# One-hots by eight small VectorE instructions, with the weight multiplied in the same step

## The chip, the cores and the metric

The kernel runs on one core of one Trainium2 chip. The metric is the device time of one execution in microseconds; lower is better.

## The reference, cut to what matters

The program is one inference step of one decoder layer: 1024 prompt tokens and 64 sample tokens, 1024 channels. After attention and a gated delta rule comes a retrieval of experts (PEER), the part that the change touches. Each of 8 heads chooses 16 experts of 16384 for each token; an expert is a pair of keys (e1, e2), each 0 to 127:

```python
expert = e1 * N_KEYS + e2                       # N_KEYS = 128
gate = jax.nn.softmax(sc, axis=-1)
act = jax.nn.gelu(jnp.einsum('td,thkd->thk', xb, u_tab[expert]))
return jnp.einsum('thk,thkd->td', gate * act, v_tab[expert])
```

So each token has 128 slots (8 heads x 16). Every slot needs one dot product of the token with a row of `u_tab`, and adds a row of `v_tab` with the weight gate x act.

## The kernel before, in words

Tokens lie in nine tiles of 128 (tile 0 holds the 64 sample tokens). In the first half of the kernel the mixer runs, with the first choices of experts and the dots of tiles 0 to 3 between its steps; the second half, `expert_half`, is what matters here. Each engine has its own program; the lines of the profile's kernel are given as L with a number.

**Dots and sums.** GpSimd gathers rows by indirect DMA into a ring of eight (L362). VectorE takes one dot product of 128 tokens with their rows per instruction (L424). Later, for tiles 7, 8 and 0, VectorE adds gathered rows of `v_tab` with their weights (L2337).

**The dense path.** For the six tiles 1 to 6 (`DENSE`) the rows of `v_tab` aren't gathered. The weights of a token are spread into a 128 x 128 matrix over (e2, e1), and the whole table then passes through TensorE: 128 blocks of 128 experts, once for tiles 1 to 3 and once for 4 to 6 (`v_block`, L2074). The spreading goes by groups of four tokens, 32 groups to a tile, 192 in all:

- TensorE transposes a tile's weights and key numbers (`slots_T`), ScalarE copies them to `eT` (L2180): three rows of facts, weight, e1 and e2, with the 128 slots on the partitions and the tokens along the columns.
- VectorE makes the one-hots of four tokens, for both keys, in one instruction (`onehots`, L2348): 128 partitions x 1024 columns, comparing a number that is repeated over 128 columns with `iota`, which counts 0 to 127. The result lies in `ab`, a ring of four groups. It first waits for the product of the group four back.
- ScalarE multiplies the second key's one-hot of each token by its weight, four instructions of 128 x 128 in place (`weigh`, L2188), and tells TensorE by `bt_ready`.
- TensorE waits for `a_ready` (VectorE) and `bt_ready` (ScalarE), and multiplies, per token, the weighted one-hot by the other (`spread`, L2058), four products into one PSUM bank.
- ScalarE copies the bank to a stage (L2196); when 32 tokens are together it issues the spill to DRAM (L2200).

**The order.** Steps t run over lines of eight gathers each. 96 groups (tiles 1 to 3) lie in steps 0 to 8, before any table block; 32 groups each in steps 17 to 28, 33 to 44 and 49 to 56, between the first 128 table blocks (steps 10 to 59). On VectorE a step is: eight dots, one-hots spread between them from the third dot on, then a third of a choice of experts for a later tile. At steps 16, 32 and 48 VectorE normalises a tile's tokens (L418), which TensorE transposes and uses for queries (L2041). The first table block waits until the first three tiles are spilled. The loads of table blocks are issued by SyncE.

Of the kernel before, what the change touches and what calls it, by code (L numbers as in the profile page):

```python
# [7 lines left out]
ALU = mybir.AluOpType  # L8
ACT = mybir.ActivationFunctionType
AXX = mybir.AxisListType.X  # L10

P = 128
# [157 lines left out]
def groups_at(t):  # L170
    at = 0
    for n, lo, hi in W_STEPS:
        r = share(n, (lo, hi), t)
        if len(r):
            return range(at + r.start, at + r.stop)
        at += n
    return range(0)
# [123 lines left out]
def layer(nc, sems, a, out, h_rows, spill, relaid):  # L301
    with ExitStack() as ctx:
        def sb(name, shape, dt=F32):
            return ctx.enter_context(nc.sbuf_tensor(name, shape, dt))

        def sem(name):
            return sems.enter_context(nc.semaphore(name))
# [23 lines left out]
        iota = sb("iota128", [P, P])  # L331
# [12 lines left out]
        names = ("k_in keysT_ps keysT_sb prms c_ready idx_ready dots_done sm_ps sm_sb").split()  # L344
        s = {n: sem(n) for n in names}
# [24 lines left out]
        def act_rms(act, i):  # L370
            act.wait_ge(c_in[i % 3], 16 * (i // 3 + 1))
            nc.scalar.activation(cT[:, :, :].rearrange("p k t -> p (k t)"), c[:, i % 3, :], ACT.Square, accum_out=pst[:, 0:1])
            act.drain()
            nc.scalar.activation(pst[:, 1:2], pst[:, 0:1], ACT.Sqrt, scale=1.0 / D, bias=eps[:, :]).then_inc(s["prms"], 1)
# [4 lines left out]
        def act_tokens_T(act, i, b, bank_of):  # L379
            act.wait_ge(s["sm_ps"], JOBS["cT", i, b] + 1)  # L380
            nc.scalar.activation(cT[:, 4 * b:4 * b + 4, :], four(bank_of("cT", i, b)), ACT.Copy).then_inc(s["sm_sb"], 1)
# [1444 lines left out]
        def expert_half(ctx):  # L1826
            def sb(name, shape, dt=F32):
                return ctx.enter_context(nc.sbuf_tensor(name, shape, dt))
# [3 lines left out]
            eT = sb("slot_rows", [P, 3, P])  # L1832
# [9 lines left out]
            ab = late[:, 8 * D:12 * D].rearrange("p (g f q t) -> p g f q t", g=4, f=2, q=4)  # L1842
# [38 lines left out]
            def pp_of(n):  # L1881
# [1 line left out]

            LATE = KD + 6

            names = ("gate_exp gelu_done w_ready a_ready bt_ready vb_used vacc_free hs_in late_in acc_done "
                     "gate_rms en_ready sum_ready rms2 y_ready y_out").split()
            s.update({n: sem("peer_" + n) for n in names})
            wq_in = [sem(f"wq_in{b}") for b in range(2)]
# [133 lines left out]
            def _(pe):  # L2023
                t_ = nc.tensor

                def small(*name):
                    n = JOBS[name]
                    pe.wait_ge(s["sm_sb"], n - 7 if n < JOBS_B else n - 1)
                    return small_bank(n)
# [23 lines left out]
                def spread(g):  # L2053
                    dst = small("G", g)
                    pe.wait_ge(s["a_ready"], g + 1)
                    pe.wait_ge(s["bt_ready"], g + 1)
                    for q in range(4):
                        m = t_.matmul(dst[:, q * P:(q + 1) * P], ab[:, g % 4, 1, q, :], ab[:, g % 4, 0, q, :], start=True, stop=True)  # L2058
                    m.then_inc(s["sm_ps"], 1)
# [52 lines left out]
                for t in range(END):  # L2112
# [21 lines left out]
                    if t == FOLD_AT:  # L2134
                        pe.wait_ge(s["acc_done"], 3)
                        for b in range(2):
                            m = t_.matmul(small("fold", b)[0:NS, :], fold[:, :], h0[:, b * 512:(b + 1) * 512], start=True, stop=True)
# [7 lines left out]
            def _(act):  # L2145
                ac = nc.scalar
# [4 lines left out]
                def in_psum(*name):  # L2151
                    act.wait_ge(s["sm_ps"], JOBS[name] + 1)
                    return small(*name)
# [14 lines left out]
                def weights(i):  # L2168
                    act.wait_ge(s["dots_done"], i + 1)
                    if i == EARLY - 1:  # L2170
                        ac.activation(dots[:, 0, 0:HALF], dots[:, 0, 0:HALF], ACT.Gelu)
                        ac.activation(dots[:, 1:EARLY, :], dots[:, 1:EARLY, :], ACT.Gelu).then_inc(s["gelu_done"], 1)
                    else:
                        ac.activation(dots[:, i, :], dots[:, i, :], ACT.Gelu).then_inc(s["gelu_done"], 1)
# [5 lines left out]
                    ac.activation(eT[:, :, :], src[:, 0:3 * P].rearrange("p (f t) -> p f t", f=3), ACT.Copy).then_inc(s["sm_sb"], 1)  # L2180
                    act.drain()

                def weigh(g):
                    act.wait_ge(s["a_ready"], g + 1)
                    b = ab[:, g % 4, 1, :, :]
                    at = 4 * (g % 32)
                    for q in range(4):
                        m = ac.activation(b[:, q, :], b[:, q, :], ACT.Copy, scale=eT[:, 0, at + q:at + q + 1])  # L2188
                    m.then_inc(s["bt_ready"], 1)

                def spread(g):
                    src = in_psum("G", g)
                    n, at = divmod(4 * g, PIECE)
                    if at == 0 and n >= 2:
                        act.wait_ge(spilled[n % 2], 16 * (n // 2))
                    ac.activation(stages[n % 2][:, :, at:at + 4, :].rearrange("p k q r -> p q k r"),  # L2196
                                  src[:, :].rearrange("p (q k r) -> p q k r", q=4, r=EB), ACT.Copy).then_inc(s["sm_sb"], 1)
                    if at + 4 == PIECE:
                        act.wait_ge(s["sm_sb"], JOBS["G", g] + 1)
                        act.dma_start(spill[n], stages[n % 2].rearrange("p k t r -> p (k t r)")).then_inc(spilled[n % 2], 16)  # L2200
# [54 lines left out]
                for t in range(END):  # L2255
                    ask, gs_ = Q_AT.get(t), groups_at(t)
                    if t in WEIGHTS_AT:
                        weights(WEIGHTS_AT[t])
                    if t in C_AT:
                        act_rms(act, C_AT[t])  # L2260
                        if taken < made:
                            spread(taken)
                            taken += 1
                        act_tokens_T(act, C_AT[t], 0, small)
                        act_tokens_T(act, C_AT[t], 1, small)
                    for n, g in enumerate(gs_):
                        if g % 32 == 0:
                            if taken < made:
                                spread(taken)
                                taken += 1  # L2270
                            slots_T(1 + g // 32)
                        weigh(g)
                        made += 1
                        if taken < g:
                            spread(taken)
                            taken += 1
                        if ask and n == 0:
                            queries(*ask)
                        if ask and n == 1:
                            act_scores(act, *ask, small)  # L2280
                    if taken < made and not len(groups_at(t + 1)):
                        spread(taken)
                        taken += 1
                    if ask and len(gs_) < 1:
                        queries(*ask)
                    if ask and len(gs_) < 2:
                        act_scores(act, *ask, small)
                    if t in SOFT_AT:
                        soft(SOFT_AT[t])
                    if t == FOLD_AT:  # L2290
                        for b in range(2):
                            src = in_psum("fold", b)
                            ac.activation(h0[0:NS, b * 512:(b + 1) * 512], src[0:NS, :], ACT.Copy).then_inc(s["sm_sb"], 1)
                        act.drain()
                    for n in gates_in(t, 0):
                        gate_rms(n)
                    for n in gates_in(t, 1):
                        gate_T(n)
                    for n in gates_in(t, 2):
                        gate_products(n)  # L2300
                    for n in gates_in(t, 3):
                        last_rms(n)

            @block.vector
            def _(dve):
                v = nc.vector
# [35 lines left out]
                def onehots(g):  # L2342
                    if g % 32 == 0:
                        dve.wait_ge(s["sm_sb"], JOBS["eT", 1 + g // 32] + 1)
                    if g >= 4:
                        dve.wait_ge(s["sm_ps"], JOBS["G", g - 4] + 1)
                    at = 4 * (g % 32)
                    v.tensor_tensor(ab[:, g % 4, :, :, :],  # L2348
                                    eT[:, 1:3, at:at + 4].rearrange("p f (q o) -> p f q o", o=1).to_broadcast([P, 2, 4, P]),
                                    iota[:, :].rearrange("p (f q t) -> p f q t", f=1, q=1).to_broadcast([P, 2, 4, P]),  # L2350
                                    ALU.is_equal).then_inc(s["a_ready"], 1)

                def add_dense(grp):
                    dve.wait_ge(s["vb_used"], NK * (grp + 1))
# [39 lines left out]
                for t in range(END):  # L2394
                    if t < TAIL:
                        p, j = LINE[t]
# [81 lines left out]
```

## Time and profile before

| | us |
|---|---|
| median of three runs | 4112.62 (4111.65 to 4116.72) |
| span of the profiled execution | 4110.2 |
| TensorE busy | 3328.9 |
| VectorE busy | 2918.2 |
| GpSimd busy | 1912.2 |
| ScalarE busy | 1013.7 |

A busy share is a mean over stages: the mixer up to about 1885 us, then the dense path with its four stretches of one-hots (the first begins at 1899.7 us, the last ends at 3012), then the sums of tiles 7, 8 and 0 beside the second pass of the table. Durations of neighbouring VectorE instructions overlap, so the distance from start to start is what an instruction takes from the engine.

### The profile page before, as it was taken

The page shows a single profiled execution, that of the slowest core. Times are in us where ns is not written, and L with a number is a line of the kernel's source. Part 1 is how long each engine was busy: PE and PEld are TensorE (multiplying, and loading weights), DVE is VectorE, ACT ScalarE, POOL GpSimd, SP SyncE. Part 2 cuts the span into 40 slices and gives each one's busy share as a digit, 9 for nine tenths or more (in the row PEclk, how much of TensorE's full clock was granted, in tenths as well). Part 3 has the DMA queues.
Part 4 walks back from the last instruction along what each step waited for, and adds up shares of the span by engine and source line. Part 5 has one row for each costly group of instructions (what it writes and reads, how often), then busy time and mean ns, then how long its engine had stood idle before and what let it go on. Part 6 is the DMA issues. An engine that isn't in the chain of part 4 may idle for free.

```text
span 4110.2 us, 44988 instructions
## 1 busy us (share of the span) xinstructions
PE 3328.9 (81%) x16154; PEld 2636.1 (64%) x16154; DVE 2918.2 (71%) x5957; ACT 1013.7 (25%) x2464; POOL 1912.2 (47%) x1503
## 2 busy tenths in 40 slices
PE   5668998888887777674558999998993999889967
PEld 3557887787776767564446776766872667556633
DVE  0422276979898679878997986986987466774784
ACT  1114242333323232324740221221310110000013
POOL 3100003333445645575556765754665455553561
PEclk9668999999998888887889999999996999999988
DMA  6742438676877987898889999998999799998993
GB/s 171 239 137 100 164 133 309 246 307 245 335 258 282 363 321 269 303 352 343 294 308 370 373 397 356 394 377 324 384 372 397 268 367 380 397 398 328 397 359 129
DMA packets 433624, 1258.20 MB, mean 306 GB/s; under 512 B 61271, under 2 KB 178551, under 8 KB 405738
## 3 DMA queue, kind: packets, MB, share of 16 engines
q0 software_dynamic: 209232, 762.41, 49.6%
q1 hardware_dynamic: 209786, 421.53, 28.5%
q10 hardware_dynamic: 14384, 71.40, 4.4%
q8 instruction: 128, 2.10, 0.2%
q14 instruction: 94, 0.77, 0.1%
HBM read 1194.11 MB, written 86.15 MB: 311 GB/s over the span
## 4 chain that ended last, share of the span: by engine, by line
PE 26%; DMA 16%; DVE 8%; SPq 2%; ACT 1%; POOL 1%; issue 1%; DVEq 0%; ACTq 0%; POOLq 0%
PE pbank L2074 17%; DMA v_blocks<-in_peer_v_dram 8%; DMA g_ffn_sb<-in_peer_v_dram 4%; DMA expert_rows<-in_peer_v_dram,slot_data 3%; PE pbank L2103 3%; DVE expert_rows L424 3%; DVE late_sb L2348 2%; PE pbank L2041 2%; PE pbank L2058 2%; DVE late_sb L2337 2%; POOL expert_rows L362 1%; DMA expert_rows<-in_peer_u_dram,slot_data 1%; PE pbank L2109 1%; SPq L1962 1%; SPq L1948 0%
## 5 line engine op out<-in xcount | busy, mean ns | idle before, releaser
L362 POOL DMA_INDIRECT expert_rows<-in_peer_u_dram,slot_data x1088 | 1522.3, 1399 | 1759.2 <-DVE slot_data L424 1004.6
L424 DVE CUSTOM_DVE_ANT_0 expert_rows<-expert_rows,c_three 128x1024 f32<-128x1024 f32 x1088 | 1287.9, 1223 | 247.8 <-DMA expert_rows<-in_peer_u_dram,slot_data 236.4
L2074 PE MATMUL pbank<-v_blocks,w_chunks 128*128 128x512 f32 x2112 | 964.9, 613 | 140.4 <-DMA w_chunks<-spread_weights 63.6
L2074 PEld LDWEIGHTS pbank<-v_blocks,w_chunks 128*128 128x128 f32 x2112 | 645.6, 310 | 407.6 <-issue 182.3
L2337 DVE SCALAR_TENSOR_TENSOR late_sb<-expert_rows,slot_data,late_sb 128x1024 f32<-128x1024 f32 x320 | 411.9, 1287 | 131.5 <-DMA expert_rows<-in_peer_v_dram,slot_data 124.3
L362 POOL DMA_INDIRECT expert_rows<-in_peer_v_dram,slot_data x320 | 337.9, 1056 | 270.2 <-DVE late_sb L2337 227.9
L2058 PE MATMUL pbank<-late_sb 128*128 128x128 f32 x1536 | 221.5, 295 | 106.6 <-ACT late_sb L2188 102.9
L2348 DVE TENSOR_TENSOR late_sb<-slot_rows,iota 128x1024 f32<-128x1024 f32 x192 | 229.9, 1224 | 101.6 <-ACT slot_rows L2180 71.5
L2058 PEld LDWEIGHTS pbank<-late_sb 128*128 128x128 f32 x1536 | 205.7, 206 | 146.2 <-issue 137.9
L2188 ACT ACTIVATE late_sb<-late_sb,slot_rows 128x128 f32<-128x128 f32 x768 | 243.7, 392 | 96.4 <-DVE late_sb L2348 89.3
L992 PE MATMUL mbank<-cT_sb,w_ring 128*128 128x128 f32 x1536 | 188.4, 287 | 31.9 <-DMA w_ring<-relaid_weights 31.9
L992 PEld LDWEIGHTS mbank<-cT_sb,w_ring 128*128 128x128 f32 x1536 | 186.1, 203 | 32.7 <-issue 32.7
L900 PE MATMUL mbank<-aT_sb,w_ring 128*128 128x128 f32 x1536 | 186.1, 281 | 6.3 <-DMA w_ring<-relaid_weights 4.0
L900 PEld LDWEIGHTS mbank<-aT_sb,w_ring 128*128 128x128 f32 x1536 | 182.0, 198 | 6.9 <-DMA w_ring<-relaid_weights 4.2
L1127 PE MATMUL mbank<-att_pT,att_sc 128*128 128x128 f32 (+1 forms) x672 | 132.7, 280 | 7.8 <-ACT att_pT L1435 7.3
L1115 PEld LDWEIGHTS mbank<-att_sc,att_pT 128*128 128x128 f32 (+1 forms) x672 | 90.8, 214 | 71.8 <-DVE att_pT L1687 50.4
L1115 PE MATMUL mbank<-att_sc,att_pT 128*128 128x128 f32 (+1 forms) x672 | 94.3, 301 | 46.6 <-DVE att_pT L1687 43.0
L1128 PE MATMUL mbank<-att_sc,att_pT 128*128 128x128 f32 (+1 forms) x672 | 131.2, 278 | 0.0
L1446 ACT ACTIVATE att_sc<-mbank 128x512 f32<-128x512 f32 (+1 forms) x168 | 85.0, 591 | 138.7 <-PE mbank L1128 138.7
L2074 PE MATMUL pbank<-v_blocks,keysT_sb 128*128 128x512 f32 x240 | 109.6, 618 | 6.7 <-DMA v_blocks<-in_peer_v_dram 6.7
L1687 DVE TENSOR_TENSOR att_pT<-dn_rows,m_level 128x1024 f32<-128x1024 f32 (+1 forms) x59 | 70.6, 1196 | 62.0 <-PE mbank L1115 61.3
L1560 DVE SCALAR_TENSOR_TENSOR cacc_sb<-cin_sb,conv_w_sb,cacc_sb 128x128 f32<-128x128 f32 (+1 forms) x324 | 89.8, 340 | 31.7 <-ACT cacc_sb L1317 28.1
(425 smaller groups left out, 4836.9 us busy)
## 6 DMA issues: line engine op xcount, KB each, us to landing
w_ring<-relaid_weights SPq DMA_DIRECT2D x168, 1024.0 KB, 8.0
v_blocks<-in_peer_v_dram SPq DMA_DIRECT2D x196, 512.0 KB, 13.4
w_chunks<-spread_weights SPq DMA_DIRECT2D x54, 768.0 KB, 24.2
spread_weights<-weight_stage ACTq DMA_DIRECT2D x12, 2048.0 KB, 10.0
spread_weights<-late_sb ACTq DMA_DIRECT2D x12, 2048.0 KB, 10.9
late_sb<-relaid_weights ACTq DMA_DIRECT2D x20, 1024.0 KB, 8.9
expert_rows<-in_peer_u_dram,slot_data POOLq DMA_INDIRECT x1088, 9.2
w_ring<-in_w_in_dram SPq DMA_DIRECT2D x9, 1024.0 KB, 9.1
```

Source lines behind the costliest of these rows:

```text
L362: nc.gpsimd.indirect_dma_start(rows[:, n % RING, :], None, u_tab if kind == "u" else v_tab, bass.IndirectOffsetOnAxis(ap=idx[:, at:at + 1] ...
L424: nc.vector.tensor_tensor_reduce(out=rows[:, n % RING, :], in0=rows[:, n % RING, :], in1=c[:, i % 3, :], scale=1.0, scalar=0.0, op0=ALU.mu ...
L900: m = t.matmul(bank[6 + b % 2][:, c * P:(c + 1) * P], w[:, k, (n % 2) * P:(n % 2 + 1) * P], aT[:, k, :], start=(k == 0), stop=(k == KD - 1))
L992: m = t.matmul(dst[:, r * P:(r + 1) * P], w[:, k, (r % 2) * P:(r % 2 + 1) * P], cT[:, k, :], start=(k == 0), stop=(k == KD - 1))
L1115: m = t.matmul(bank[hh // 4][0:r, (hh % 4) * P:(hh % 4) * P + r], bt[0:r, hh, 0:r], rhs, start=False, stop=(hh % 4 == 3))
L1127: t.matmul(bank[b][0:r, o:o + r], xx[0:r, hh, 1, 0:r], t1[0:r, hh, 0:r], start=True, stop=True)
L1128: m = t.matmul(bank[b][0:r, o + P:o + P + r], t1[0:r, hh, 0:r], xx[0:r, hh, 1, 0:r], start=True, stop=True)
L2058: m = t_.matmul(dst[:, q * P:(q + 1) * P], ab[:, g % 4, 1, q, :], ab[:, g % 4, 0, q, :], start=True, stop=True)
L2074: m = t_.matmul(bank[2 * i + b][:, :], w[:, i * P:(i + 1) * P, r], block[:, b * 512:(b + 1) * 512], start=(e == 0), stop=(e == NK - 1))
L2188: m = ac.activation(b[:, q, :], b[:, q, :], ACT.Copy, scale=eT[:, 0, at + q:at + q + 1])
L2337: v.scalar_tensor_tensor(h, rows[:, n % RING, :], dots[:, i, k:k + 1], h, ALU.mult, ALU.add).then_inc(used[n % RING], 1)
L2348: v.tensor_tensor(ab[:, g % 4, :, :, :], eT[:, 1:3, at:at + 4].rearrange("p f (q o) -> p f q o", o=1).to_broadcast([P, 2, 4, P]), iota[:, ...
```

## The change

In `onehots` the single comparison over 1024 columns is replaced by eight scalar instructions of 128 columns, two per token. The key number is now a scalar read from `eT`, one value per partition, and `iota` is the only tensor that is read. For the second key the weight is a second scalar, and the product is made in the same instruction. The scaling on ScalarE, its semaphore and TensorE's wait for it go.

```diff
-            names = ("gate_exp gelu_done w_ready a_ready bt_ready vb_used vacc_free hs_in late_in acc_done "
+            names = ("gate_exp gelu_done w_ready a_ready vb_used vacc_free hs_in late_in acc_done "
@@ TensorE, spread(g)
                     pe.wait_ge(s["a_ready"], g + 1)
-                    pe.wait_ge(s["bt_ready"], g + 1)
@@ ScalarE
-                def weigh(g):
-                    act.wait_ge(s["a_ready"], g + 1)
-                    b = ab[:, g % 4, 1, :, :]
-                    at = 4 * (g % 32)
-                    for q in range(4):
-                        m = ac.activation(b[:, q, :], b[:, q, :], ACT.Copy, scale=eT[:, 0, at + q:at + q + 1])
-                    m.then_inc(s["bt_ready"], 1)
-
...
-                        weigh(g)
                         made += 1
@@ VectorE, onehots(g)
                     at = 4 * (g % 32)
-                    v.tensor_tensor(ab[:, g % 4, :, :, :],
-                                    eT[:, 1:3, at:at + 4].rearrange("p f (q o) -> p f q o", o=1).to_broadcast([P, 2, 4, P]),
-                                    iota[:, :].rearrange("p (f q t) -> p f q t", f=1, q=1).to_broadcast([P, 2, 4, P]),
-                                    ALU.is_equal).then_inc(s["a_ready"], 1)
+                    for q in range(4):
+                        v.tensor_scalar(ab[:, g % 4, 0, q, :], iota[:, :], eT[:, 1, at + q:at + q + 1], None, ALU.is_equal)
+                        m = v.tensor_scalar(ab[:, g % 4, 1, q, :], iota[:, :], eT[:, 2, at + q:at + q + 1],
+                                            eT[:, 0, at + q:at + q + 1], ALU.is_equal, ALU.mult)
+                    m.then_inc(s["a_ready"], 1)
```

## Rows read from the trace of the kernel before

**Rows 1.** The page: busy us, share of the span and instructions.

```profile
PE 3328.9 (81%) x16154; PEld 2636.1 (64%) x16154; DVE 2918.2 (71%) x5957; ACT 1013.7 (25%) x2464; POOL 1912.2 (47%) x1503
```

**Rows 2.** Busy us by stretch: length, PE, PEld, DVE, ACT, POOL (instructions), clock, DMA.

```profile
1899.70:2111.00 211.30, 120.53 (x757) 106.29 (x758) 208.16 (x327) 159.91 (x473) 118.30 (x70) 0.85 0.83 299
...
2231.00:2348.00 117.00, 108.51 (x428) 83.61 (x429) 90.94 (x175) 26.82 (x73) 76.22 (x52) 0.94 0.98 365
...
2869.00:3017.00 148.00, 144.76 (x612) 114.01 (x611) 135.75 (x271) 55.38 (x158) 94.82 (x61) 0.99 0.95 356
```

**Rows 3.** Waits from 1899 to 2130 us: total, times, longest.

```profile
PE pbank L2058 <- ACT late_sb L2188: 99.7, 78, 14.2
POOL expert_rows L362 <- DVE slot_data L424: 96.0, 55, 6.0
...
DVE expert_rows L424 <- DMA expert_rows<-in_peer_u_dram,slot_data: 1.9, 1, 1.9
```

**Rows 4.** The chain that ended last, in the first stage: start, us, what.

```profile
1904.33 1.14 DVE expert_rows L424
1905.47 1.14 DVE late_sb L2348
```

**Rows 5.** The page's groups: one-hots (VectorE) and scaling (ScalarE).

```profile
L2348 DVE TENSOR_TENSOR late_sb<-slot_rows,iota 128x1024 f32<-128x1024 f32 x192 | 229.9, 1224 | 101.6 <-ACT slot_rows L2180 71.5
...
L2188 ACT ACTIVATE late_sb<-late_sb,slot_rows 128x128 f32<-128x128 f32 x768 | 243.7, 392 | 96.4 <-DVE late_sb L2348 89.3
```

**Rows 6.** Timeline at the end of the first stage: start, us, instruction.

```profile
2109.75 1.23 DVE L2348 TENSOR_TENSOR late_sb<-slot_rows,iota 128x1024 f32<-128x1024 f32 x1
...
2115.32 0.33 ACTq L2200 DMA_DIRECT2D spread_weights<-late_sb  x1
```

**Rows 7.** The chain that ended last, where it passes from VectorE to TensorE.

```profile
2230.45 1.30 DVE c_three L418
2231.80 1.98 PE pbank L402 x8
```

**Rows 8.** Timeline and one line's durations (min/median/max): small VectorE instructions elsewhere.

```profile
177.64 0.29 DVE L1768 TENSOR_SCALAR expert_rows<-expert_rows,sums 128x128 f32<-128x128 f32 x1 [11.17 <-PE mbank L1185]
177.84 0.28 DVE L1769 TENSOR_TENSOR dn_vb<-mbank,m_pair_diag 128x128 f32<-128x128 f32 x1
178.04 0.28 DVE L1768 TENSOR_SCALAR expert_rows<-expert_rows,sums 128x128 f32<-128x128 f32 x1
...
101.40 0.74 DVE L1558 TENSOR_SCALAR cacc_sb<-cin_sb,conv_w_sb 128x64 f32<-128x64 f32 x4 [73.00 <-ACT cin_sb L1365]
...
L1558 DVE TENSOR_SCALAR cacc_sb<-cin_sb,conv_w_sb x12: 249/251/405, 101.4 to 108.9; 128x64 f32<-128x64 f32 x12
...
1047.20 2.35 DVE L1560 SCALAR_TENSOR_TENSOR cacc_sb<-cin_sb,conv_w_sb,cacc_sb 128x128 f32<-128x128 f32 x8
...
2125.46 0.18 DVE L473 TENSOR_SCALAR best_ab<-best_idx 128x32 uint32<-128x32 uint32 x1
2125.55 0.18 DVE L474 TENSOR_SCALAR best_ab<-best_idx 128x32 uint32<-128x32 uint32 x1
```

**Rows 9.** Waits from 2130 to 3060 us: total, times, longest.

```profile
DVE late_sb L2348 <- ACT slot_rows L2180: 70.3, 3, 27.9
...
PE pbank L2074 <- DMA v_blocks<-in_peer_v_dram: 42.7, 10, 6.3
...
DVE late_sb L2348 <- PE pbank L2058: 29.2, 9, 5.7
```

**Rows 10.** Timeline: two scalar instructions of 1024 columns and the gathers beside them.

```profile
3132.76 1.14 POOL L362 DMA_INDIRECT expert_rows<-in_peer_u_dram,slot_data  x1 [0.30 <-issue]
...
3133.03 0.75 DVE L2373 TENSOR_SCALAR late_sb<-weight_stage,gate_stats 128x1024 f32<-128x1024 f32 x1
...
4007.00 1.07 POOL L362 DMA_INDIRECT expert_rows<-in_peer_v_dram,slot_data  x1 [0.30 <-issue]
...
4007.60 0.99 DVE L2373 TENSOR_SCALAR v_blocks<-weight_stage,gate_stats 128x1024 f32<-128x1024 f32 x1
```

## The prediction

> **What bounds the kernel now.** I read the page's busy shares first [rows 1]: no engine is busy throughout, so the answer has to be found by stage. The one-hots run from 1899.7 to 3012 us, so I asked for the busy time of each engine in the stretches between [rows 2]. In the first, 1899.7 to 2111 us, VectorE is busy for 208.16 of 211.30 us while TensorE has 120.53, ScalarE 159.91 and GpSimd 118.30. VectorE sets the pace there. In the two later stretches shown it is the other way round: TensorE has 108.51 of 117 and 144.76 of 148 us, VectorE 90.94 and 135.75.
>
> The waits of the first stage agree [rows 3]. GpSimd waits 96.0 us for VectorE's dot products, TensorE waits 99.7 us for ScalarE's scaling, but VectorE waits for a gathered row once, 1.9 us, and never for TensorE. So the 99.7 us is idle time of an engine that is not late; ScalarE's step stands in the way only between two engines that both have time. The chain of waits says it directly [rows 4]: a dot, then one-hots, 1.14 us each, and so on in turn. The reader should take 1.14 us and not the 1224 ns duration [rows 5] as the price of a one-hot instruction: consecutive instructions overlap by some 0.08 us, and what counts is start to start.
>
> At the end of the stage TensorE and ScalarE are a little behind [rows 6]: the last one-hot instruction starts at 2109.75 us (and ends near 2111), and the last spill is issued at 2115.32. But VectorE goes on with dots, and at 2230.45 us TensorE is waiting for VectorE's normalised tokens before it can start the next queries [rows 7]. The end of the first stage therefore passes on through VectorE, not through the spill.
>
> **The change, part by part.** Removed from ScalarE: four scalings per group of four tokens, 768 in all, 392 ns each, 243.7 us busy [rows 5]. With them goes the wait for the scaled one-hots ahead of TensorE's product. In the first stage this shortens the way from a finished one-hot to its product by 1.28 us (four scalings), but it is beside VectorE's work, which is the longer. At the stage's end the spill could leave about 2 us earlier; the row at 2230 says that TensorE would only wait longer for VectorE. I count zero. If VectorE were not the bound, these 2 us would be the gain. Nothing is moved past another queue entry: on ScalarE the copy out of PSUM and the spill's issue follow as before; the wait of VectorE for the product four groups back stays and has never held it in the first stage.
>
> Added on VectorE: 8 instructions of 128x128 in place of one of 128x1024, in 192 groups. Half of them have one scalar read from memory, half have two. The price of the first kind has a row: the state's scaling of the same shape with one such scalar starts at 177.64, the next instruction at 177.84, the next at 178.04 [rows 8]. Neighbouring starts there are 0.19 to 0.20 us, so I take 0.195. It fits the form: a scalar instruction over 1024 columns takes 0.75 us [rows 10] against 0.29 over 128, so 0.51 ns a column, half of the two-tensor form's 1.05 ns (1.22 against 0.28). The halved rate is spent on what every instruction costs: of 0.195 us only 0.065 are columns. Four in a row with 64 columns, where nothing else stands between, take 0.74 us with 251 ns for the last, (0.74 - 0.25) / 3 = 0.163 us start to start [rows 8]; 64 more columns make 0.196. Two rows, one price.
>
> The second kind, two scalars, is in no row. Lower end: the second scalar is free, 0.195. Upper end: it costs what one scalar adds to the two-tensor form, eight of which take 2.35 us, 0.29 each, against 0.20 without a scalar [rows 8]; that makes 0.195 + 0.09 = 0.285. I take 0.21, near the lower end, since the nearest row is the same operation on the same shape, and the second comparison-and-product rides in the same pass over the columns. A group then costs 4 x 0.195 + 4 x 0.21 = 1.62 us against 1.14: 0.48 us more (0.42 to 0.78).
>
> First stage, 96 groups (three tiles of 32), none of it hidden: 96 x 0.48 = 46 us (40 to 75).
>
> The other 96 groups lie in three sets of 32, where TensorE is the bound. Each adds 32 x 0.48 = 15 us to VectorE. What hides it: VectorE waits 70.3 us for the three refills of the slot rows (it reaches each set ahead of TensorE) and 29.2 us for products [rows 9]. The tightest is the last set, 12 us of VectorE idle in 148 [rows 2]; 15 us against 12 leaves 3, and VectorE leads the product by up to four groups. I count zero, bound 5. Without that cover it would be another 46.
>
> Beside GpSimd: scalar instructions of this form can collide with a gather's issue. Rows show it twice [rows 10]: a 128x1024 scalar instruction that began 0.27 us into a gather took 0.75 us as elsewhere, one that began 0.60 us into one took 0.99. So a stall of 0.24 us for some. The first stage has 70 gathers: 0 to 17 us. With scalar instructions on VectorE for 60% of the stage (155 of 258 us) and one of two shown hit, 70 x 0.6 x 0.24 / 2 = 5 us. GpSimd itself has room: 118 of 211 us busy.
>
> Sum: span 4110.2 + 46 + 5 = 4161.2. The median of the runs is 2.4 us above the span of the profiled execution, so 4163.6, say 4164.
>
> **The rivals.**
>
> (a) The delay is partly given back. From 2130 to 3060 us TensorE waits 42.7 us for table blocks, at a DMA share near 1 [rows 2, 9]. A slower VectorE spreads its gathers, and blocks could land earlier. For: the transfers share engines. Against: the bytes are the same, and VectorE's runs ahead of each set, when it gathers fastest, remain. Half of 42.7 us gives 4164 - 21 = 4143.
>
> (b) The lock at full price. A gather's issue and a scalar instruction exclude each other for whole instructions: about one wait of up to 1 us for each of the 70 gathers, half of that on average and the other end all of it: 35 to 70 us in place of 5, 4194 to 4229. Against it: the 0.75 us row, which began inside a gather and lost nothing. The Trainium skill's page "SBUF — State Buffer", section "Who interferes with whom", states this rule: a VectorE instruction in a two-port mode and a GpSimd instruction share a port pair, and the second to issue blocks until the first is done. By that rule the 0.75 us row should have been longer; the 0.99 us row agrees with a wait.
>
> (c) The other side: not slower. The scalar reads could overlap in a run of like instructions. Two without a scalar from memory start 0.09 us apart over 32 columns [rows 8]; 96 more columns at 0.51 ns make 0.14, and 8 x 0.14 = 1.12 us against 1.14. The first stage is then even: 4112.6 - 2 = 4111. It decides below 0.142 us an instruction, and pays over 0.2% only below 0.132 (96 x 8 x 0.011 = 8 us). Against it: the run of four at 0.163 with half the columns.
>
> (d) Two dear scalars: at 1.92 us a group, 75 us, with the stalls 4193.
>
> **How the numbers follow.** Forecast (4150 to 4180) 0.60; (a) 0.14; (b) 0.07; (d) 0.13; (c) 0.06, of which 0.02 gain more than 0.2%. A difference of 0.2%, about 8 us, is what a measurement of this kernel can tell from none. So slower 0.94, same 0.04, faster 0.02. The range runs from 4135, which holds most of (a), to 4205, which holds (d) and the lower part of (b); some 0.15 stay outside.
>
> **What would show it.** Right: from the first one-hot to the last of the 96th group some 260 us instead of 211, VectorE near 98% busy in it; 1536 scalar instructions with starts 0.195 to 0.21 apart; ScalarE's busy time 244 us less; the waits for slot rows down from 70 to about 40 us. From the third set on everything should stand some 50 us later and no more. Wrong: starts near 0.14 (c) or 0.24 (d); scalar instructions of 0.5 to 1 us in number (b); the delay at the end of the third set well under that at the end of the first stage (a); TensorE waiting for VectorE in the later sets, which I priced at nothing.

## The result, and the profile after

The changed kernel takes 4158.39 us in the median of four runs (4152.73 to 4164.59), the kernel before 4112.68: ratio 1.0111, 95% interval 1.0095 to 1.0128. It is slower, 46 us of 4113. The prediction said 4164, in 4135 to 4205. The time was met by a sum in which one term was too small and another, on the other side, was missing; the experiments below take them apart.

The page of the changed kernel: busy us and share of each engine, then the groups of the new instructions (the first kind reads one scalar from memory, the second two) and the gathers.

```profile
PE 3365.7 (81%) x16154; PEld 2671.8 (64%) x16154; DVE 3047.6 (73%) x7301; ACT 798.0 (19%) x1696; POOL 1784.8 (43%) x1503
...
L362 POOL DMA_INDIRECT expert_rows<-in_peer_u_dram,slot_data x1088 | 1396.9, 1284 | 1940.2 <-DVE slot_data L424 1195.0
...
L2339 DVE TENSOR_SCALAR late_sb<-iota,slot_rows 128x128 f32<-128x128 f32 x768 | 222.2, 290 | 57.0 <-ACT slot_rows L2179 57.0
L2340 DVE TENSOR_SCALAR late_sb<-iota,slot_rows 128x128 f32<-128x128 f32 x768 | 259.4, 338 | 0.0
```

Against [rows 1] ScalarE has 216 us less (243.7 us of scaling are gone, what it still does takes a little longer) and VectorE 129 us more. GpSimd has 127 us less, though it issues the same gathers; that was not forecast.

The changed kernel by stretch (length, then busy us of TensorE, weight loads, VectorE, ScalarE and GpSimd with their instructions, the granted clock, DMA share and GB/s): the first stage and the last set.

```profile
1893.30:2167.00 273.70, 160.52 (x766) 145.29 (x766) 271.88 (x995) 57.14 (x96) 73.39 (x70) 0.63 0.66 234
2912.00:3072.00 160.00, 154.10 (x642) 120.29 (x643) 157.24 (x495) 21.52 (x37) 76.32 (x61) 0.98 0.95 350
```

These answer to [rows 2]. The first stage is 274 us long in place of 211, with VectorE still busy throughout (271.88 of 273.70) and ScalarE's 159.91 us down to 57.14. In the last set VectorE now stands at 157.24 of 160, where it had 135.75 of 148: there it has become a second bound beside TensorE.

The waits of the changed kernel, total, times and longest: two of the first stage (1895 to 2170 us).

```profile
POOL expert_rows L362 <- DVE slot_data L424: 195.0, 53, 8.4
...
PE pbank L2057 <- DVE late_sb L2340: 120.9, 59, 13.7
```

And three of the stretch from 2130 to 3060 us.

```profile
DVE late_sb L2339 <- ACT slot_rows L2179: 56.7, 3, 24.9
PE pbank L2073 <- DMA v_blocks<-in_peer_v_dram: 33.8, 9, 7.5
DVE expert_rows L424 <- DMA expert_rows<-in_peer_u_dram,slot_data: 20.4, 36, 1.9
```

TensorE's 99.7 us of waiting for ScalarE in the first stage [rows 3] did not go away. It waits 120.9 us for VectorE instead. This is what an idle time is worth whose engine is not late: it changes its name. In the later stretch VectorE waits less for slot rows (56.7 against 70.3; some 40 were forecast) and no longer for products (29.2 before, [rows 9]), and TensorE waits 33.8 us for table blocks against 42.7. In the last set TensorE now waits for VectorE, which the prediction priced at nothing (from 2911 to 3137 us):

```profile
PE pbank L2057 <- DVE late_sb L2340: 6.2, 2, 3.6
```

The timeline of the changed kernel between two dots (start, us, instruction): one group of eight, with a gather beside it.

```profile
1901.72 0.28 DVE L2339 TENSOR_SCALAR late_sb<-iota,slot_rows 128x128 f32<-128x128 f32 x1
1901.92 0.34 DVE L2340 TENSOR_SCALAR late_sb<-iota,slot_rows 128x128 f32<-128x128 f32 x1
...
1902.08 1.00 POOL L362 DMA_INDIRECT expert_rows<-in_peer_u_dram,slot_data  x1 [7.38 <-DVE slot_data L424]
1902.18 0.28 DVE L2339 TENSOR_SCALAR late_sb<-iota,slot_rows 128x128 f32<-128x128 f32 x1
1902.37 0.34 DVE L2340 TENSOR_SCALAR late_sb<-iota,slot_rows 128x128 f32<-128x128 f32 x1
...
1903.53 1.22 DVE L424 CUSTOM_DVE_ANT_0 expert_rows<-expert_rows,c_three 128x1024 f32<-128x1024 f32 x1
```

Read the starts, not the durations. From one scalar to the next instruction it is 0.19 to 0.20 us, from two scalars 0.26. Four pairs take 1903.53 - 1901.72 = 1.81 us; the single instruction took 1.14 [rows 4]. So a group costs 0.67 us more, and 96 groups 64 us. The gather runs in the midst of them, takes hardly longer than the 0.94 us of the shortest ones, and the starts keep their distance; in the whole stage no new instruction is followed by the next new one later than 0.34 us after its start.

Where the time went, by marks that both kernels have: ScalarE's copies of the slot rows for tiles 4, 5 and 6 (the starts of the three later sets), and VectorE's first addition of the dense sums. The kernel before:

```profile
2256.01 0.49 ACT L2180 ACTIVATE slot_rows<-pbank 128x384 f32<-128x384 f32 x1 [10.15 <-PE pbank L2050]
...
2557.35 0.49 ACT L2180 ACTIVATE slot_rows<-pbank 128x384 f32<-128x384 f32 x1 [10.15 <-PE pbank L2050]
...
2869.19 0.49 ACT L2180 ACTIVATE slot_rows<-pbank 128x384 f32<-128x384 f32 x1 [10.15 <-PE pbank L2050]
...
3086.23 3.68 DVE L2358 TENSOR_TENSOR weight_stage<-weight_stage,pbank 128x512 f32<-128x512 f32 x6
```

The changed kernel:

```profile
2312.80 0.49 ACT L2179 ACTIVATE slot_rows<-pbank 128x384 f32<-128x384 f32 x1 [10.15 <-PE pbank L2050]
...
2615.98 0.49 ACT L2179 ACTIVATE slot_rows<-pbank 128x384 f32<-128x384 f32 x1 [10.15 <-PE pbank L2050]
...
2911.76 0.49 ACT L2179 ACTIVATE slot_rows<-pbank 128x384 f32<-128x384 f32 x1 [10.15 <-PE pbank L2050]
...
3136.66 3.67 DVE L2349 TENSOR_TENSOR weight_stage<-weight_stage,pbank 128x512 f32<-128x512 f32 x6
```

The very first copy, for tile 1, stands at 1888.19 us before and at 1881.76 after; the code ahead of it is the same, and over the traces below it lies between 1882 and 1897. So lengths between marks are compared, not positions:

| stretch | before | after | difference |
|---|---|---|---|
| first copy to copy for tile 4 (first stage) | 367.8 | 431.0 | +63.2 |
| tile 4 to tile 6 (first two later sets) | 613.2 | 599.0 | -14.2 |
| tile 6 to the addition (last set) | 217.0 | 224.9 | +7.9 |
| addition to the end of the span | 1024.0 | 1017.8 | -6.2 |

With the 6.4 us that the changed kernel is ahead at the first copy this makes 44.3 us, the difference of the spans. The first row is larger than forecast; the second and third were together forecast at nothing, bounded by 5, and the second is a gain. The last row has unchanged work; over the traces it lies between 1018 and 1026, so I read nothing into it. The first three can be judged by the traces below in which the stretch in question is as before: 366 to 371, 611 to 613 and 215 to 219 us. The gain of the second row lies between the copies for tiles 5 and 6 (311.8 us before, 295.8 after), not between those for tiles 4 and 5 (301.3 and 303.2).

### The profile page after: what moved, and what is told of

It reads as the page before. It is cut to its first block, busy times and chain, and to the rows that moved or that the text cites. A ratio compares the mean times of both kernels' runs of the same rounds, so it can differ in the third digit from the quotient of the medians.

```text
span 4154.5 us, 45564 instructions
## 1 busy us (share of the span) xinstructions
PE 3365.7 (81%) x16154; PEld 2671.8 (64%) x16154; DVE 3047.6 (73%) x7301; ACT 798.0 (19%) x1696; POOL 1784.8 (43%) x1503
## 4 chain that ended last, share of the span: by engine, by line
PE 23%; DMA 14%; DVE 14%; SPq 2%; POOL 1%; issue 1%; ACT 1%; DVEq 0%; ACTq 0%; POOLq 0%
PE pbank L2073 16%; DMA v_blocks<-in_peer_v_dram 8%; DVE expert_rows L424 4%; DVE late_sb L2340 3%; DMA expert_rows<-in_peer_v_dram,slot_data 3%; PE pbank L2102 3%; DVE late_sb L2339 2%; DMA g_ffn_sb<-in_peer_v_dram 2%; PE pbank L2041 2%; DVE late_sb L2327 2%; PE pbank L2057 1%; POOL expert_rows L362 1%; DMA expert_rows<-in_peer_u_dram,slot_data 1%; PE pbank L2108 1%; DMA sums<-in_peer_v_dram 1%
## 5 line engine op out<-in xcount | busy, mean ns | idle before, releaser
L362 POOL DMA_INDIRECT expert_rows<-in_peer_u_dram,slot_data x1088 | 1396.9, 1284 | 1940.2 <-DVE slot_data L424 1195.0
L2057 PE MATMUL pbank<-late_sb 128*128 128x128 f32 x1536 | 260.6, 332 | 131.8 <-DVE late_sb L2340 127.1
L2057 PEld LDWEIGHTS pbank<-late_sb 128*128 128x128 f32 x1536 | 243.9, 238 | 172.5 <-issue 125.9
L2339 DVE TENSOR_SCALAR late_sb<-iota,slot_rows 128x128 f32<-128x128 f32 x768 | 222.2, 290 | 57.0 <-ACT slot_rows L2179 57.0
L2340 DVE TENSOR_SCALAR late_sb<-iota,slot_rows 128x128 f32<-128x128 f32 x768 | 259.4, 338 | 0.0
L2187 ACT ACTIVATE late_sb<-pbank 128x512 f32<-128x512 f32 x96 | 57.4, 597 | 354.0 <-PE pbank L2057 354.0
L2187 ACT ACTIVATE weight_stage<-pbank 128x512 f32<-128x512 f32 x96 | 57.4, 597 | 317.2 <-PE pbank L2057 317.2
## 6 DMA issues: line engine op xcount, KB each, us to landing
w_ring<-relaid_weights SPq DMA_DIRECT2D x168, 1024.0 KB, 7.8
v_blocks<-in_peer_v_dram SPq DMA_DIRECT2D x196, 512.0 KB, 11.2
spread_weights<-weight_stage ACTq DMA_DIRECT2D x12, 2048.0 KB, 10.3
late_sb<-relaid_weights ACTq DMA_DIRECT2D x20, 1024.0 KB, 8.3
w_ring<-in_w_in_dram SPq DMA_DIRECT2D x9, 1024.0 KB, 8.6
```

The lines of the kernel that those rows point to most:

```text
L362: nc.gpsimd.indirect_dma_start(rows[:, n % RING, :], None, u_tab if kind == "u" else v_tab, bass.IndirectOffsetOnAxis(ap=idx[:, at:at + 1] ...
L2339: v.tensor_scalar(ab[:, g % 4, 0, q, :], iota[:, :], eT[:, 1, at + q:at + q + 1], None, ALU.is_equal)
L2340: m = v.tensor_scalar(ab[:, g % 4, 1, q, :], iota[:, :], eT[:, 2, at + q:at + q + 1], eT[:, 0, at + q:at + q + 1], ALU.is_equal, ALU.mult)
```

## The experiments

The times of each are compared with the kernel before in alternating runs on the same chip. The lengths between marks are of one profiled execution each. Four questions: what makes the second instruction dear, what ScalarE's scaling was worth, what the later sets do, and why they do it.

**One scalar for both keys.**

```diff
-                        m = v.tensor_scalar(ab[:, g % 4, 1, q, :], iota[:, :], eT[:, 2, at + q:at + q + 1],
-                                            eT[:, 0, at + q:at + q + 1], ALU.is_equal, ALU.mult)
+                        m = v.tensor_scalar(ab[:, g % 4, 1, q, :], iota[:, :], eT[:, 2, at + q:at + q + 1], None, ALU.is_equal)
```

> The changed kernel with the weight left out: both one-hots are comparisons with one scalar from memory, nothing is multiplied. Theory (the second scalar read costs 0.06 us, as the trace of the changed kernel suggests with 0.255 from its start to the next against 0.195): eight starts 0.195 us apart, 1.56 us a group in place of 1.81, first stage 24 us shorter than the changed kernel's, some 4134 us if the stage passes through to the end. Rival (the dearer instruction is dear for its product, or the end isn't set by VectorE in the first stage): starts or end as in the changed kernel, 4158 us.

Measured: 4143.86 us, ratio to the kernel before 1.0084 (1.0062 to 1.0107), between the two forecasts. The first stretch is 406.5 us, 24.5 less than in the changed kernel. The theory's 24 us are there in the stage. At the end less of it arrives (0.84% against 1.11%, 11 us, with intervals of 7 to 9 us either way): with a faster VectorE the two later sets take 608.2 us in place of 599.0. That would fit sets that answer to VectorE the wrong way round, but one trace does not show it: the next kernel, with the same pace of VectorE, has 601.8 us there.

**The product by a constant.**

```diff
-                                            eT[:, 0, at + q:at + q + 1], ALU.is_equal, ALU.mult)
+                                            1.0, ALU.is_equal, ALU.mult)
```

> The changed kernel with the second key's product by a constant 1.0 in place of the weight from memory (the weight is left out). If the 0.06 us of the second instruction are the second scalar's read: starts 0.195 us apart for both kinds. If they are the second operation: 0.255 us as in the changed kernel.

The durations (min/median/max ns) of the second key's instruction, first in the changed kernel:

```profile
L2340 DVE TENSOR_SCALAR late_sb<-iota,slot_rows x768: 327/335/498, 1893.5 to 3065.1; 128x128 f32<-128x128 f32 x192
```

with one scalar and no product:

```profile
L2340 DVE TENSOR_SCALAR late_sb<-iota,slot_rows x768: 266/275/419, 1906.6 to 3055.2; 128x128 f32<-128x128 f32 x192
```

and with the product by a constant:

```profile
L2340 DVE TENSOR_SCALAR late_sb<-iota,slot_rows x768: 266/274/419, 1908.6 to 3053.2; 128x128 f32<-128x128 f32 x192
```

The starts say the same: from an instruction for the second key to the next new one it is 0.26 us in the changed kernel and 0.20 in both of the others (medians over the first stage). So the second operation is free here, and the second scalar's read costs 0.06 us. This settles the term that no row of the kernel before held. The single execution with the constant took 4149.62 us.

**No scaling on ScalarE, one-hots as before.**

```diff
-                        weigh(g)
...
-                    pe.wait_ge(s["bt_ready"], g + 1)
```

> The kernel before with ScalarE's scaling and its semaphore taken away (the weight is left out), the one-hots as before. Theory (VectorE alone sets the first stage): nothing but about 2 us at the hand-over, which TensorE then waits for VectorE: 4111 to 4113 us, the first stage 211 us long. Rival (the 99.7 us that TensorE waited for the scaling lie in the path): at least 0.3 us a group, 30 us or more, 4083 us or less.

Measured: 4107.45 us against 4107.66, ratio 1.0003 (0.9987 to 1.0018). The first stage of this kernel by stretch, and its waits:

```profile
1901.50:2113.00 211.50, 126.90 (x774) 118.11 (x774) 209.53 (x332) 58.32 (x98) 119.55 (x70) 0.78 0.84 303
```

```profile
PE pbank L2057 <- DVE late_sb L2338: 95.3, 43, 12.9
```

VectorE needs its 211 us as before, and TensorE's 99.7 us are now 95.3 us of waiting for VectorE. Taking 244 us of work from ScalarE is worth nothing here. The half of the change that takes work away was beside the path, the half that adds work was on it.

**The change in the later sets alone, and in the first stage alone.** The edit makes `FUSED` a range of groups, `range(96, 192)` or `range(0, 96)`:

```diff
+                    if g in FUSED:
...
+                    else:
                         v.tensor_tensor(ab[:, g % 4, :, :, :],
...
@@ ScalarE
-                        weigh(g)
+                        if g not in FUSED:
+                            weigh(g)
```

> The first 96 groups as before (one comparison, ScalarE's scaling), the last 96 as in the change. Theory A (only the first stage costs, later sets are hidden): 4113 us. Rival B (a slower VectorE in the later sets spreads the gathers, and TensorE's table blocks come sooner; in the changed kernel the delay fell from 58.6 us at the third refill of slot rows to 42.6 us at the fourth): 4097 to 4105 us, below both kernels. Rival C (the later sets cost in part): 4118 to 4130 us.

> The first 96 groups as in the change, the last 96 as before. Theory A: all of the loss, 4158 us. Rival B (the later sets of the changed kernel gave back 10 to 16 us): 4168 to 4175 us. Rival C (the later sets cost): 4140 to 4150 us.

Measured: later sets alone 4103.31 us against 4107.66, ratio 0.9990 (0.9977 to 1.0003); first stage alone 4172.52 us, ratio 1.0167 (1.0148 to 1.0185). The first stage alone loses 65 us, more than the whole change. The later sets alone are no loss; their interval holds a small gain and also none. (4103.31 us lies in rival B's range, but that range was set against 4113, and the kernel before had 4107.66 beside it. Rival B's 58.6 and 42.6 us of delay stand at the copies for tiles 5 and 6.) By marks: with the change in the sets, tile 4 to tile 6 takes 601.8 us, and tile 6 to the addition 225.8; without it, behind a changed first stage, 611.4 and 216.0. So the first two sets give back about 10 us and the last takes as much; between the kernels before and after it was 14 and 8. By these marks, and by the 65 us, the forecast that the sets are hidden (theory A) does not hold; nor does rival B at its full size for all three sets. The next kernel puts the first two sets to the test by themselves.

**The change in the first two later sets alone**, `FUSED = range(96, 160)`:

> As the kernel before, but the 64 groups of the first two later sets (tiles 4 and 5) as in the change; first stage and last set as before. Rival B (the two sets give back 11 to 14 us from the third to the fifth refill of slot rows, and only the last set costs 8 to 9 us): 4107.7 - 12 = 4096 us, faster than both kernels. Theory A (later sets are hidden and the differences between the traces are noise): 4108 us.

Measured: 4096.17 us against 4107.18, ratio 0.9973 (0.9957 to 0.9988). This kernel leaves nothing out and is 11 us faster than the kernel before. Tile 4 to tile 6 is 601.5 us, and the last set, as before the change, 218.0.

**Why? VectorE slowed by work that does nothing**, in the same 64 groups of the kernel before (`SLOWED = range(96, 160)`). First the half for one key once more, then both keys (`0:2`, `1:3` and `[P, 2, 4, P]` in place of `0:1`, `1:2` and `[P, 1, 4, P]`):

```diff
+                    if g in SLOWED:
+                        for _ in range(1):
+                            v.tensor_tensor(ab[:, g % 4, 0:1, :, :],
+                                            eT[:, 1:2, at:at + 4].rearrange("p f (q o) -> p f q o", o=1).to_broadcast([P, 1, 4, P]),
+                                            iota[:, :].rearrange("p (f q t) -> p f q t", f=1, q=1).to_broadcast([P, 1, 4, P]),
+                                            ALU.is_equal)
+                            dve.drain()
                     v.tensor_tensor(ab[:, g % 4, :, :, :],
```

> As the kernel before, with VectorE slowed in the first two later sets by work that does nothing: half of the one-hot (512 columns) is made once more ahead of the whole, 0.6 us and a drain for each of 64 groups, about the 0.67 us that the change adds. If it is VectorE's later dots and gathers that let TensorE's table blocks land sooner: 11 to 14 us between the third and the fifth refill as with the small instructions, 4096 us. If it is what the small instructions leave to GpSimd (its gather takes 1.00 us beside them and 1.68 beside the two-tensor form): no gain or a loss, 4108 us or more.

> The same with the whole one-hot made twice, 1.14 us and a drain more for each of the 64 groups, 78 us in all against waits of VectorE of about 42 us for the two refills, some 20 us for products and 50 us for rows. If slowing VectorE helps until it becomes the bound: TensorE's waits for table blocks as low as in the half, but waits for one-hots in their place, 4098 to 4125 us. If slowing does nothing: 4108 us until the slack is used up, then the same loss.

Measured: half more 4094.65 us, ratio 0.9966 (0.9951 to 0.9980); twice 4125.73 us, ratio 1.0050 (1.0036 to 1.0064). In the traces the half adds 0.76 us a group from start to start, 49 us in 64 groups, and the whole 1.29 us, 83 us. So useless work of 49 us makes the kernel 13 us faster, about as much as the change in these sets does, with the old instruction and ScalarE's scaling in place. The gain comes with the delay; it needs neither the form of the instruction nor what the small instructions leave to GpSimd. The waits from 2130 to 3060 us with half more:

```profile
DVE expert_rows L425 <- DMA expert_rows<-in_peer_u_dram,slot_data: 31.4, 45, 2.6
...
PE pbank L403 <- DVE c_three L419: 22.1, 3, 13.9
PE pbank L2075 <- DMA v_blocks<-in_peer_v_dram: 18.8, 9, 3.6
```

and of those with the whole made twice, from 2180 to 3120 us:

```profile
PE pbank L2059 <- ACT late_sb L2189: 28.0, 14, 6.8
PE pbank L403 <- DVE c_three L419: 27.2, 3, 15.0
...
PE pbank L2075 <- DMA v_blocks<-in_peer_v_dram: 11.9, 5, 4.2
```

TensorE's wait for table blocks falls with VectorE's pace: 42.7 us [rows 9], 18.8, 11.9 (13.9 in the window of the other two). What rises is its wait for VectorE: for normalised tokens (10.6 us before, 22.1, 27.2) and at last for the weighted one-hots, which follow VectorE's (28.0). Of the three paces the middle one is best. I read it so: the useless work costs nothing as long as VectorE would have waited anyway, for slot rows, products and rows; it does its dots later, and so the gathers are spread. The waits agree with this; the spreading itself is put to the test next.

**Fewer rows under way**, with the one-hots as before:

```diff
                 pool.wait_ge(used[n % RING], n // RING)
+            if kind == "u" and p in PART_AT and 10 <= PART_AT[p] + k // STEP < 48:
+                pool.wait_ge(used[(n - 6) % RING], (n - 6) // RING + 1)
```

> The kernel before, one-hots and scaling as they were, but from step 10 to step 47 a gather waits until the dot six rows back is done (eight in the kernel before), so that at most six rows are under way. If it is gathers in bursts that hold up TensorE's table blocks: less waiting for blocks (42 us in the kernel before, 18 us with VectorE slowed) and 4092 to 4102 us without any work added. If it is VectorE's pace for another reason: 4108 us, or more where dots wait for rows.

> The same with five rows. A gather lands 9.2 us after its issue, so five rows allow a dot in 1.84 us, 15 us for a step's eight beside 3 us of one-hots: near the 18 us that TensorE takes for a step of the sets. Bursts as the cause: table blocks wait less still, but dots and one-hots come late where a step is short; 4090 to 4115 us. No bursts: 4108 us or more.

Measured: six 4133.87 us, ratio 1.0061 (1.0038 to 1.0083); five 4172.84, ratio 1.0155 (1.0131 to 1.0179). With six rows, waits from 2130 to 3060 us, and the page's row on the table blocks (us from issue to landing at the end):

```profile
DVE expert_rows L426 <- DMA expert_rows<-in_peer_u_dram,slot_data: 105.2, 86, 5.1
PE pbank L404 <- DVE c_three L420: 60.7, 3, 37.7
...
PE pbank L2076 <- DMA v_blocks<-in_peer_v_dram: 11.8, 3, 7.2
...
v_blocks<-in_peer_v_dram SPq DMA_DIRECT2D x196, 512.0 KB, 10.3
```

The first half of the mechanism holds: with fewer rows under way the blocks land in 10.3 us (13.4 in the kernel before, 11.2 in the changed one, 8.9 with five rows), and TensorE waits 11.8 us for them in place of 42.7. But VectorE then waits 105.2 us for rows (48.4 before) and is late with the tokens, 60.7 us against 10.6. The net is a loss, against a forecast of 4092 to 4102. The profiled execution with six rows is the fastest of its six, at 4116.96 us, so these waits don't account for all of it.

**Six rows in the steps of the two sets only** (17 to 28 and 33 to 44):

> The kernel before with at most six rows under way, but only in the steps of the first two later sets (17 to 28 and 33 to 44); in the steps between, where VectorE hurries to the next tile's normalised tokens, eight as before. With six rows from step 10 to 47 the table blocks landed sooner (waits 11.8 us in place of 42.7), but the normalised tokens came late (TensorE waited 60.7 us in place of 10.6). If both hold, in the sets alone the first gain stays and most of the loss goes: 4095 to 4105 us. If the loss comes from the sets' own steps: 4115 us or more.

Measured: 4107.32 us against 4110.90, ratio 0.9994 (0.9983 to 1.0006). No difference that counts, where 4095 to 4105 was forecast. The profiled execution is the fastest of its twelve, at 4099.35 us: in it tokens are 13.1 us late, the wait for blocks is 31.3 us, and tile 4 to tile 6 takes 601.8 us, as short as with the change. So the gain can occur with this limit, but the median doesn't have it, and one trace can't say why. A limit on rows is not the same as a slower VectorE.

## Why the prediction was right, and where it was wrong

**The bound and the sign: right.** That VectorE alone sets the first stage, that its loss passes on through VectorE and not through the spill, and that ScalarE's scaling and TensorE's 99.7 us are worth nothing, is shown by the kernel without scaling (ratio 1.0003) and by the one with the change in the first stage alone (+65 us); in the changed kernel TensorE still waits for the first normalised tokens after the stage, 8.4 us (10.6 before). Counting start to start in place of durations was right: by durations the eight instructions would be 4 x 0.274 + 4 x 0.335 = 2.44 us, by starts 1.81.

**The first kind of instruction: right**, 0.195 us, from a row of another line.

**The second kind: mis-sized.** I took 0.21 us, between 0.195 and 0.285, with the reason that the second scalar rides in the same pass. It measured 0.255: the product does ride along (0.274 us with a constant), the second scalar's read does not. It costs 0.06 us, about what the first one costs over an instruction without (0.195 against the estimate of 0.14). Rival (d), one scalar's price over the two-tensor form, was 0.03 too high, and I was 0.045 too low: the truth lay nearer to the rival. The first stage's term was 46 us and is 64 by the starts; the stage is 274 us long and not 260.

**The stalls beside GpSimd: wrong.** I added 5 us. 64 us by the starts and 63.2 between the marks leave hardly any room for them, and the gather that runs among the new instructions takes 1.00 us. Of rival (b), the lock for whole instructions, nothing is left in this stage: GpSimd's 70 gathers of the stage took 118.30 us beside the old instruction [rows 2] and 73.39 beside the new. The rule that was cited for it, of the Trainium skill's page "SBUF — State Buffer" under "Who interferes with whom", is not what this trace shows for instructions at 0.51 ns a column. Another rule of that section, that an instruction with two inputs in SBUF contends with a GpSimd instruction that reads SBUF, agrees with the rows: before, gathers beside the old instruction, which had two such inputs, took longer, 1.68 us against 1.00. (The 0.99 us instruction of [rows 10], which began inside a gather, stays unexplained.)

**The later sets: wrong, in both directions.** I counted zero, bounded by 5. The last set costs 8 to 10 us: it has the least cover, as the text said, but 32 x 0.67 = 21 us met 12 of idle time. The first two sets give back 10 to 14 us. This is rival (a), which I had at 21 us and as an alternative to the forecast; it is a part of what happened, and its sign came: a smaller delay after the sets than at the end of the first stage. Its argument against, that the bytes are the same, was true and beside the point: what matters is whether TensorE's blocks come while it waits, not how many bytes there are.

So the sum 46 + 5 + 0 became 63 - 14 + 8 = 57 by the marks of this one execution, and the rest of its difference (-6 at the beginning, -6 behind the sets) lies in parts with unchanged work. That the total came within 6 us of the median is luck in part: a term too small cancelled against a gain that was left out. One thing does not add up: the first stage alone lost 65 us and the sets alone gained 4, which makes 61, and the whole change lost 46 (39 to 53 by its interval). The marks make 57; no run shows why the whole change costs some 11 us less than its parts.

Does the gain in the two sets come through the table blocks? The traces say so. TensorE's products with table blocks between the copies for tiles 4 and 6 (busy us, mean ns, then the wait ahead of them), in the kernel before and in the one with the change in these two sets alone:

```profile
L2074 PE MATMUL pbank<-v_blocks,w_chunks 128*128 128x512 f32 x984 | 456.5, 618 | 37.2 <-DMA v_blocks<-in_peer_v_dram 37.2
L2076 PE MATMUL pbank<-v_blocks,w_chunks 128*128 128x512 f32 x984 | 449.1, 610 | 32.8 <-DMA v_blocks<-in_peer_v_dram 32.8
```

The wait falls by 4.4 us and the products by 7.4; together this is the 11.7 us between the marks. In the kernel changed throughout it is 10.4 and 3.9 us, of 14.2. The two go together, for a late block can also cost time after it has come. In the kernel before, a block on time and one late:

```profile
2392.90 5.43 PE L2074 MATMUL pbank<-v_blocks,w_chunks 128*128 128x512 f32 x12
2402.03 6.82 PE L2074 MATMUL pbank<-v_blocks,w_chunks 128*128 128x512 f32 x12 [2.81 <-DMA v_blocks<-in_peer_v_dram]
```

The granted clock was 1.00 (2.4 GHz) in the first of these stretches and 0.79, between the levels of 1.2 and 2.4 GHz, in the second, which TensorE began after 2.81 us of waiting. Not every late block is followed by slow products (some take 5.51 us), but between these marks products are slow only behind late blocks: by 14.7 us in all in the kernel before, by 7.2 with the change in the two sets. How much of the gain falls to the wait and how much to the products varies, as the products' busy time differs by 3.5 us among the traces whose sets are as before (453.0 to 456.5).

What stays open is what delays the blocks. Slowing VectorE lowered the wait and the time, in two ways of slowing it. Limiting the rows to six throughout lowered the wait, and the time rose, as other waits came in its place; limiting them in the two sets alone did neither clearly. That the gathers hold up the blocks is the likeliest reading, and not shown by itself.

## What to carry to other kernels

Splitting one wide VectorE instruction into eight small ones trades columns for starts: even at half the time per column, 128 columns were 0.065 us (an estimate from 0.51 ns a column) of a 0.195 us step, and a second scalar from memory added 0.06 us. Work taken from an engine that others wait for is worth nothing when those others wait for a third one anyway; see which wait takes its place. Where transfers are the scarce thing, an engine that runs ahead of need can cost the one that is late, so a change that slows it deserves a number below zero among the bounds.

## What the runs showed of the hardware that was not expected

A gather's issue on GpSimd took 1.68 us beside the two-tensor comparisons and 1.00 us beside scalar instructions. The comparisons are not alone in this: beside dots only it takes 1.68 us in the changed kernel too (at 2140.12 us). In the timeline of the kernel before:

```profile
1913.72 1.68 POOL L362 DMA_INDIRECT expert_rows<-in_peer_u_dram,slot_data  x1 [0.60 <-DVE slot_data L424]
```

Some of the small instructions show a duration of up to 0.49 us, though the next one starts on time, 0.19 us later. In the timeline of the changed kernel:

```profile
2143.89 0.49 DVE L2339 TENSOR_SCALAR late_sb<-iota,slot_rows 128x128 f32<-128x128 f32 x1
2144.08 0.36 DVE L2340 TENSOR_SCALAR late_sb<-iota,slot_rows 128x128 f32<-128x128 f32 x1
```

And TensorE's granted clock in the first stage fell from 0.85 [rows 2] to 0.63, between its levels of 1.2 and 2.4 GHz, as its products came further apart; it cost nothing there, since TensorE had time.
